# A feed-forward with two more hidden tiles through seven-product blocks, and its gate scaling on another engine

## What was changed

PLAIN goes from 4 to 2, so a layer has 20 blocks (9 and 11) where it had 18 (7 and 11). The gate's multiplication by the norm goes from POOL to DVE. DVE's order within a block, and the place of the third product in PE's order, are changed. The splits of the first two output weights of a half come after the last block's outputs, on ACT and DVE, where they were within it. What prepares a layer's first block is placed around the two plain tiles that are left.

```diff
@@ -29,7 +29,7 @@
 NCH = T // C
 SAMPLE = NCH - 1
 LEVELS = 6
-PLAIN = 4
+PLAIN = 2
 KQ = KD // 2
 SAMPLE_LEVELS = 3
 MEMT = 256
@@ -751,11 +751,6 @@
                 pool.wait_ge(sum_made, 4 * q + 3)
                 nc.gpsimd.tensor_tensor(a12, a12, a11, ALU.subtract).then_inc(sum_made, 1)
 
-            def gate_by_norm(l, q):
-                u = q - BLOCKS * l + PLAIN
-                pool.wait_ge(c12_made, q + 1)
-                nc.gpsimd.tensor_tensor(gate[:, u % 2, :], gate[:, u % 2, :], rstd, ALU.mult).then_inc(gate_normed, 1)
-
             def feed_forward(l):
                 for k in range(KD):
                     pool.wait_ge(h_ready, 2 * KD * l + k + 1)
@@ -769,7 +764,6 @@
                     for q in qs:
                         if q < qs[-1]:
                             weight_sums(q + 1)
-                        gate_by_norm(l, q)
 
             feed_forward(0)
             pool.wait_ge(h_ready, 2 * KD)
@@ -1500,11 +1494,11 @@
                 first = half == 0 and q == qs[0]
                 pe.wait_ge(gate_w_lo, q + 1)
                 of_product(0, weights(1, 0), stream(0, 0))
-                of_product(2, weights(1, 0, KQ), stream(KQ, 0))
                 pe.wait_ge(sums_lo, 2 * q + 1)
                 if first:
                     pe.wait_ge(t_lo, 4 * l + 1)
                 of_product(1, weights(3, 0), sums_of_stream(t2_parts))
+                of_product(2, weights(1, 0, KQ), stream(KQ, 0))
                 pe.wait_ge(sums_lo, 2 * q + 2)
                 if first:
                     pe.wait_ge(t_lo, 4 * l + 2)
@@ -1519,10 +1513,6 @@
             def feed_forward(l, norm, new_x):
                 w1 = first_three(norm + 1, new_x)
                 project_parts(w1, P, x_parts, KD)
-                for u in range(2, PLAIN):
-                    w = take_parts()
-                    for c in range(2):
-                        project_parts(w, c * P, x_parts, KD)
                 for half in range(2):
                     qs = blocks_of(l, half)
                     for q in qs:
@@ -1986,7 +1976,7 @@
                 n = block_at[q]
                 act.wait_ge(weights_in[n % RING], landed(n))
                 if q == qs[0]:
-                    act.wait_ge(tile_ready, units[split_at[ffn_split(l) + PLAIN - 2 + KD * half]][3])
+                    act.wait_ge(tile_ready, units[split_at[ffn_split(l) + (PLAIN + KD - 2 if half else 0)]][3])
                 else:
                     act.wait_ge(product[2], q)
                 f(weights_of(1, q, 0), block_ring(q)[:, :, 0:P], ACT.Copy).then_inc(gate_w_hi, 1)
@@ -2033,7 +2023,7 @@
                 for q in qs:
                     u = q - BLOCKS * l + PLAIN
                     act.wait_ge(product[0], q + 1)
-                    act.wait_ge(u2_made, q)
+                    act.wait_ge(c11_made, q)
                     f(p1_copy, product_sum(q, 0), ACT.Copy).then_inc(p1_copied, 1)
                     if q > qs[0]:
                         f_hi(l, half, q - 1)
@@ -2041,9 +2031,6 @@
                         high_gate_w(l, half, q + 1)
                         high_sums(l, half, q + 1, 0)
                         high_sums(l, half, q + 1, 1)
-                    else:
-                        high_weights()
-                        high_weights()
                     act.wait_ge(gate_normed, q + 1)
                     f(gate[:, u % 2, :], gate[:, u % 2, :], ACT.Silu).then_inc(gate_ready, 1)
                     if q + 1 < qs[-1]:
@@ -2078,19 +2065,17 @@
                     f(gate[:, u % 2, :], gate[:, u % 2, :], ACT.Silu).then_inc(gate_ready, 1)
                     tile[0] += 2
 
+                high_sums_of_stream(l, True)
                 silu(0)
-                for u in range(1, PLAIN):
-                    if u + 1 < PLAIN:
-                        high_weights()
-                    if u == PLAIN - 1:
-                        high_sums_of_stream(l, True)
-                        high_blocks_first(l, 0)
-                    silu(u)
+                high_blocks_first(l, 0)
+                silu(1)
                 high_sums_of_stream(l, False)
                 for half in range(2):
                     for part in range(2):
                         high_sums(l, half, blocks_of(l, half)[0], part)
                     block_outputs(l, half)
+                    high_weights()
+                    high_weights()
                     if half:
                         act.wait_ge(tile_free, tile[0])
                     else:
@@ -2610,28 +2595,28 @@
                     g = gate[:, (q - BLOCKS * l + PLAIN) % 2, :]
                     p1, p6, p2, p5, p7, p3, p4 = [product_sum(q, m) for m in range(7)]
                     dve.wait_ge(p1_copied, q + 1)
-                    dve.wait_ge(product[2], q + 1)
-                    v.tensor_tensor(g[:, 0:HALF], p2, p1_copy, ALU.add).then_inc(c11_made, 1)
-                    if q > qs[0]:
-                        f_of_block(l, half, q - 1)
-                    if q < qs[-1]:
-                        low_gate_w(q + 1)
                     dve.wait_ge(product[1], q + 1)
                     dve.wait_ge(c21_made, q)
                     v.tensor_tensor(u2, p6, p1_copy, ALU.add).then_inc(u2_made, 1)
+                    if q > qs[0]:
+                        f_of_block(l, half, q - 1)
+                    dve.wait_ge(product[2], q + 1)
+                    v.tensor_tensor(g[:, 0:HALF], p2, p1_copy, ALU.add).then_inc(c11_made, 1)
                     if q > qs[0]:
                         f_low(l, half, q - 1)
                     dve.wait_ge(product[3], q + 1)
                     dve.wait_ge(u2_made, q + 1)
                     v.tensor_tensor(u4, p5, u2, ALU.add).then_inc(u4_made, 1)
-                    if q == qs[-1]:
-                        low_weights()
+                    if q < qs[-1]:
+                        low_gate_w(q + 1)
                     dve.wait_ge(product[4], q + 1)
                     dve.wait_ge(u4_made, q + 1)
                     v.tensor_tensor(up[:, HALF:T], p7, u4, ALU.add).then_inc(c22_made, 1)
                     v.tensor_tensor(u2, p7, u2, ALU.add).then_inc(u3_made, 1)
                     dve.wait_ge(product[5], q + 1)
                     v.tensor_tensor(g[:, HALF:T], p3, u4, ALU.add).then_inc(c12_made, 1)
+                    dve.wait_ge(c12_made, q + 1)
+                    v.tensor_tensor(g, g, rstd, ALU.mult).then_inc(gate_normed, 1)
                     if q < qs[-1]:
                         low_sums(q + 1, 0)
                     dve.wait_ge(product[6], q + 1)
@@ -2662,9 +2645,7 @@
                     dve.wait_ge(tile_free, n + 2)
                     link(v.tensor_copy(hi, g))
                     v.tensor_tensor(lo, g, hi.bitcast(F32), ALU.subtract).then_inc(f_ready, 1)
-                    if u + 2 < PLAIN:
-                        low_weights()
-                    if u == PLAIN - 2:
+                    if u == 0:
                         low_sum_of_stream(4 * l + 1, t2_parts, y[:, KQ:KD, HALF:T])
                         low_sum_of_stream(4 * l + 2, t1_parts, y[:, 0:KQ, 0:HALF])
                         low_blocks_first(l, 0)
@@ -2674,6 +2655,8 @@
                     for part in range(2):
                         low_sums(blocks_of(l, half)[0], part)
                     block_outputs(l, half)
+                    low_weights()
+                    low_weights()
                     for c in range(KD):
                         if half:
                             n = ffn_in_end[KF * (l + 1) - 1] + c
```

## The program it belongs to

```python
mixed = jnp.concatenate([o_mix.astype(h.dtype), o_mem.astype(h.dtype)], axis=-1) @ w_out
h = h + rms_norm(mixed, W['g_post_mix'][l])
f = rms_norm(h, W['g_pre_ffn'][l]) @ W['w_ffn_in'][l]
f = (jax.nn.silu(f[..., :D_FF]) * f[..., D_FF:]) @ W['w_ffn_out'][l]
h = h + rms_norm(f, W['g_post_ffn'][l])
```

## The kernel as it stood

| | before |
|---|---|
| time, median of 3 runs | 1909.32 us (1905.07 to 1916.76) |
| the profiled execution: time, span | 1909.32 us, 1907.6 us |
| mean granted TensorE clock | 0.959 |
| busy: PE, DVE, ACT, POOL | 90%, 53%, 37%, 20% |
| matmuls of plain and output tiles (L874) | x3984, 541.3 us busy |
| matmuls of the blocks in arena_r (L1487) | x2592, 367.3 us busy |
| POOL gate by norm (L757) | x36, mean 2239 ns, 3% of the chain that ended last |

### Profiler output for the unedited kernel

The page is one execution under the profiler, slowest core; times in us unless marked ns, Lnnn a source line. Parts: engine busy times, 40 slices in busy tenths (PEclk is TensorE's granted clock), DMA queues, the critical chain, the costliest instruction groups (busy, mean ns, idle before and its releaser), DMA issues.

```text
span 1907.6 us, 37434 instructions
## 1 busy us (share of the span) xinstructions
PE 1709.4 (90%) x16574; PEld 1546.5 (81%) x16574; DVE 1004.4 (53%) x1415; ACT 702.4 (37%) x1189; POOL 374.2 (20%) x279
## 2 busy tenths in 40 slices
PE   7999998889788999999997999878878999999994
PEld 6677777689577988998897999755467999998894
DVE  3446224655435488168855555343136685288743
ACT  4225025333445334234423322445345343233322
POOL 0000015110000155046610000100001362166400
PEclk9999999999788999999999999879988999999997
DMA  8221130020334235544351521443842223233221
GB/s 295 78 70 52 56 100 5 3 58 4 121 93 165 89 120 171 197 145 153 124 162 56 194 68 34 135 133 102 197 127 94 71 79 92 82 89 89 94 78 50
DMA packets 210450, 196.84 MB, mean 103 GB/s; under 512 B 14328, under 2 KB 199800, under 8 KB 208880
## 3 DMA queue, kind: packets, MB, share of 16 engines
q1 hardware_dynamic: 205760, 175.46, 30.3%
q0 software_dynamic: 4528, 18.98, 2.8%
HBM read 175.44 MB, written 45.85 MB: 116 GB/s over the span
## 4 chain that ended last, share of the span: by engine, by line
PE 42%; DVE 11%; issue 7%; ACT 6%; POOL 4%; DMA 1%; DVEq 0%; SPq 0%; ACTq 0%; POOLq 0%
PE banks L874 27%; POOL qmem L757 3%; PE banks L1458 3%; PE banks L1487 3%; DVE qmem L2599 2%; PE banks L1218 2%; ACT arena_r L1992 2%; ACT arena L1816 2%; PE banks L839 1%; PE banks L1416 1%; PE banks L1325 1%; PE banks L1385 1%; ACT arena_r L2002 1%; DVE arena_r L2573 1%; DMA ring<-in_w_ffn_out 1%
## 5 line engine op out<-in xcount | busy, mean ns | idle before, releaser
L874 PE MATMUL banks<-arena_r 128*128 128x288 f32 x3984 | 541.3, 298 | 13.0 <-DVE arena_r L2509 12.9
L874 PEld LDWEIGHTS banks<-arena_r 128*128 128x128 f32 x3984 | 535.6, 190 | 15.3 <-issue 13.1
L1487 PE MATMUL banks<-arena_r 128*128 128x288 f32 x2592 | 367.3, 299 | 36.8 <-DVE arena_r L2573 35.7
L1487 PEld LDWEIGHTS banks<-arena_r 128*128 128x128 f32 x2592 | 351.2, 190 | 49.0 <-DVE arena_r L2573 47.8
L825 PE MATMUL banks<-arena,ring 128*128 128x288 f32 (+2 forms) x808 | 199.1, 408 | 0.9 <-ACT mkvt L1676 0.7
L825 PEld LDWEIGHTS banks<-arena,ring 128*128 128x128 f32 (+2 forms) x808 | 150.4, 187 | 48.5 <-issue 1.0
L2496 DVE TENSOR_TENSOR arena_r<-ring,arena_r 128x1408 fp32r<-128x1408 f32 (+2 forms) x48 | 84.5, 1764 | 146.9 <-ACT arena_r L1961 146.4
L1218 PE MATMUL banks<-consts,arena 128*128 128x128 f32 (+3 forms) x548 | 86.4, 303 | 41.9 <-DVE arena L2543 12.9
L1623 ACT ACTIVATE arena<-banks 128x576 f32<-128x576 f32 (+1 forms) x65 | 42.0, 648 | 221.1 <-PE banks L825 107.3
L2010 ACT ACTIVATE arena_r<-ring 128x1024 fp32r<-128x1024 f32 x72 | 75.9, 1059 | 124.2 <-POOL ring L750 76.1
L2573 DVE TENSOR_TENSOR arena_r<-ring,arena_r 128x1024 fp32r<-128x1024 f32 x72 | 115.5, 1609 | 8.8 <-ACT arena_r L2010 8.8
(11 more groups left out here) (281 smaller groups left out, 2411.7 us busy)
## 6 DMA issues: line engine op xcount, KB each, us to landing
ring<-in_w_ffn_in SPq DMA_DIRECT2D x88, 512.0 KB, 5.1
ring<-in_w_ffn_out SPq DMA_DIRECT2D x32, 704.0 KB, 4.6
out<-in_cache_win_g SPq DMA_DIRECT2D x16, 1016.0 KB, 7.7
ring<-in_a_w_in SPq DMA_DIRECT2D x10, 1024.0 KB, 5.1
arena<-in_cache_win_g SPq DMA_DIRECT2D x80, 128.0 KB, 6.2
arena<-h_scratch SPq DMA_DIRECT2D x4, 2304.0 KB, 9.3
arena<-in_cache_mem SPq DMA_DIRECT2D x16, 512.0 KB, 4.9
arena<-in_cache_win_g SPq DMA_DIRECT2D x16, 512.0 KB, 5.8
```

The source lines that it names most:

```text
L874: last = mm(banks[:, s + a, 0:HALF], w[i][:, k, c0:c0 + P], x[j][:, k, a * HALF:(a + 1) * HALF], start=(k == 0 and m == 0), stop=(k == nk ...
L1487: last = mm(banks[:, bank, 0:HALF], lhs(i, k), rhs(j, k), start=(k == i == j == 0), stop=(k == KQ - 1 and j == 1))
```

## On the chip

New time over old: 1.0162, so slower.

The changed kernel takes 1942.12 us (median of 4 runs, 1939.41 to 1945.12), the kernel before 1911.70 us (4 runs); the ratio is 1.0162, interval 1.0125 to 1.0199. It is slower by 30.4 us. The kernel before is measured anew with each comparison, so that its median differs a little from one to the next. The execution profiled of it is a fifth one and took 1946.99 us; its span is 1945.1 us. In the changed kernel L1481 is the matmuls of the blocks, L868 those of the plain and output tiles, L2558 DVE's split of a block's weight sums, L2481 its split of other weights.

A forecast was written before the change was run, and what follows sets the result against it. TensorE was taken to bound plain tiles and a half's first blocks, a loop through DVE, POOL and ACT the later blocks. The terms -48 + 27 + 16 + 3 = -2 us, leaning to a better pace, gave 1904 us, range 1880 to 1924.

The forecast's parts named there:

- TensorE waits some 5 us after each last block: After each half's last block: output weights split only then, TensorE idle some 5 us, then slower clock; four times, 27 us.
- The slower matmuls: Matmuls after the idle time behind each last block: 1.7 us by estimate for a slower clock, four times.
- A pace of 11.4 us a block: All blocks: estimated between 11.15 and 12.92 us; 20 blocks cost 228 us, 24 us less a layer, 48 in all.
- Removing POOL's multiplication: Later blocks' loop: POOL's 2.34 us leaves it, DVE takes the multiplication over for an estimated 0.8 us.
- stop competing with POOL: Blocks, stretch of the gate's multiplication: DVE, taking it over, no longer competes with POOL there; no separate size.
- The start of a layer's first block: Each layer's first block: hiding plain tiles lost, second product needs the sums; some 8 us more a layer, 16 in all.
- the 227 us of before: A layer's 18 blocks before; with two dropped plain tiles, about 227 + 25 = 252 us against 228 for 20 blocks.
- 3 us at the start of the second halves: Each second half's first block: its second product waits 1.6 us earlier in the order; 3 us in all.
- The strongest way to slower: Blocks: DVE, with the multiplication added, keeps the pace at 12.0 us; 40 blocks cost 24 us more, 1928 us.

## Review

### Why the prediction was wrong

The prediction was 1904 us, no change; measured were 1942.1 us against 1911.7 us, 1.6% slower. The main cause of the measured outcome: the splits of the first two output weights of each half stand behind the last block's outputs, so TensorE idles 5.05 us at each of the four places (20.2 us of waits that the kernel before doesn't have) and then runs slower for a moment. With that part alone undone the kernel took 1911.3 us, the time of before: it costs 29 to 31 us, and 24 us by the medians with four plain tiles. The other two parts nearly cancel: two plain tiles instead of four cost 12 to 18 us, the blocks' inside alone gains 11.4 us (1899.7 us). The prediction had this main cause at its size; what it had wrong are two other terms, which it set against it.

- *That TensorE waits some 5 us after each last block, and runs slower after it, 27 us in all.* Right. The wait is 5.05 us: the last product is over at 771.2, what its combination, SiLU, multiplication and ACT's part of the split take ends at 773.2, and ACT's weight split of 1.3 us and DVE's of 1.6 us later TensorE starts, at 776.3. The slower matmuls were put at 1.7 us a place, by an estimate; the 528 matmuls behind each wait took 1.5 to 2.8 us more, and behind one of them the next half's first block another 1.5 us. The whole came to 29.7 us in the feed-forwards. The chain ahead of the seam in the changed kernel, timeline of ACT and DVE:

```profile
771.81 0.76 DVE L2584 TENSOR_TENSOR qmem<-arena,qmem 128x576 f32<-128x576 f32 x1
772.61 0.68 ACT L2043 ACTIVATE arena_r<-qmem 128x576 fp32r<-128x576 f32 x1 [0.98 <-DVE qmem L2584]
773.20 2.62 ACT L1951 ACTIVATE arena_r<-ring 128x1408 fp32r<-128x1408 f32 x2
...
774.59 3.16 DVE L2481 TENSOR_TENSOR arena_r<-ring,arena_r 128x1408 fp32r<-128x1408 f32 x2 [0.51 <-ACT arena_r L1951]
```

- *A pace of 11.4 us a block, between the early blocks of before (11.15 us) and its later ones (12.92 us).* This term was mis-sized, and it is the first of two that failed: the pace is 11.83 us, and 40 blocks times 0.43 us are 17 us. The figure was a point between two readings and not the length of a loop. What set the pace is a loop that the change itself makes by putting the second product right behind the first, ahead of the third: five products (8.24 us), the combination of the sixth (0.46), the scaling (0.76), a wait for the sums (0.34) and their split (1.89) stand between a block's second product and the next one's, and with the gaps that is 11.82 us. The loop can be drawn from the two orders ahead of a run, but not its length: with the split at the 1.21 us that it takes by itself and no wait for the sums it would be about 10.8 us by estimate, less than TensorE's own 11.15 us; the rest is the wait for POOL's sum and the time in which POOL holds up DVE's split. With the third product put back ahead of the second and nothing else changed, the kernel in which only the blocks' inside is changed went from 1899.7 us (0.9947 of before) to 1880.3 us (0.9857 of before), and even then its pace was 11.57 us: a loop through DVE, POOL and ACT, without TensorE, bounds there. Removing POOL's multiplication, on which the prediction put the gain, gave 7 us by itself (1904.0 us), with a pace of 12.58 us. The larger gain is DVE's new order, which the prediction gave no term of its own: with it added the feed-forwards took another 22.9 us less, and TensorE's new order then took 17.6 us of that back. Nor did DVE stop competing with POOL, as the prediction had it: the scaling on DVE now meets POOL's fourth sum of weights, which in most blocks takes 1.92 us there instead of 1.29 us, and that in turn lengthens the split in the loop from 1.21 to 1.89 us.
- *The start of a layer's first block costs some 8 us more.* The second term that failed. TensorE is through with its plain tile at 649.9 and at the second block at 676.94: 27.1 us for a block of 11.83 us, a loss of 15.2 us. Before, the first block took 16.3 us against 11.15 us, a loss of 5.1 us, so the start costs 10.1 us more and not 8. But the sum left out those 5.1 us altogether: it took 20 blocks at the even pace and added 8 us, and the 227 us of before, from which it subtracted them, already held the start that lost 5.1 us. So 15.2 - 8 = 7.2 us a layer, 14.5 us in all, are missing, 10 of them from this slip of the books. The rest, 2 us a layer, is of the size of what DVE's preparation lost beside POOL's sums: two splits of 128x1152 in it took 2.42 and 2.41 us, where two such splits with POOL idle took 2.62 us together; that it is just this isn't shown.
- *3 us at the start of the second halves.* Right: there is a wait of 1.84 us before the second product, where it was 0.27 us before.

Put together, -2 + 17 + 14.5 = 29.5 us: with these two terms at their measured size the same sum comes to the measured difference, 30.4 us by the medians and 27.8 us in the feed-forwards. That it comes so close is in part luck, since the seams cost 2.7 us more than the sum had, and the second block of each half, at about 11.2 us, took less than the 11.83 us reckoned for it. The strongest way to slower that the prediction named, a pace of 12.0 us because DVE has the multiplication too, was near in size, but its cause wasn't DVE alone, and it was priced without the start of the layer.

### What to carry to other kernels

Work put behind the last step of a pipelined stretch, in queues that run in order, has nothing left to hide it, and it uncovers the tail of that step as well (3.0 and 2.0 of the 5.05 us here); work that prepares the next stretch belongs into the last step, where the engines have no next step to prepare. The pace of such a loop is to be worked out as the length of each cycle through the engines, TensorE's own products included, and with the lengths that operations have beside each other and not alone, before a number is taken between two readings. The order of the same work can be worth more than moving an operation to a faster engine: here DVE's order gained 22.9 us, TensorE's cost 17.6 us, and the move gained 9.3 us. When start losses are added to a sum, check that the number they are set against has none in it.

### What the runs showed of the hardware

TensorE's clock answers to such waits. In the changed kernel the 60 matmuls of a block's second to sixth product take 8.24 us; those that came after 8.99 us of idleness took 10.51 us. A shorter wait cost as much: in the kernel with only the blocks' inside changed the same 60 took 10.58 us after 3.78 us of idleness. Windows of the changed kernel (PE, PEld, DVE, ACT, POOL busy us; granted clock; DMA share; GB/s):

```profile
660.00:680.00 20.00, 15.00 (x95) 14.96 (x96) 13.83 (x16) 4.76 (x7) 5.18 (x4) 0.75 0.31 104
680.00:700.00 20.00, 19.59 (x148) 19.36 (x147) 18.34 (x25) 7.69 (x10) 11.57 (x8) 1.00 0.65 211
```

The granted clock is 0.75 on average in the stretch with the long wait, so partly at the lower of its levels, 1.2 GHz, and 1.00 (2.4 GHz) in the next. After the four waits of 5.05 us the same 528 matmuls took 72.00, 72.06, 73.38 and 72.19 us, against 70.5 to 70.9 us in the kernel before, which has no wait there; after the third of them the granted clock was 0.78 for 14 us. The Trainium skill's page "TensorE: Matmul & The Clock Gate" (What's actually happening) says that activity releases a throttle and names these two levels; the trace agrees.

DVE and POOL hold each other up where both operands of DVE's instruction are in SBUF. The split of 128x1024 takes 1.21 us by itself and 1.89 us beside POOL's sum of weights, and that sum takes 1.92 us beside DVE's scaling instead of 1.29 us. Timeline of POOL in the changed kernel:

```profile
882.17 1.29 POOL L750 TENSOR_TENSOR ring<-ring 128x512 f32<-128x512 f32 x1 [2.19 <-DVE arena_r L2550]
883.54 1.92 POOL L752 TENSOR_TENSOR ring<-ring 128x512 f32<-128x512 f32 x1
```

POOL's sum started at the moment of DVE's scaling, 883.54, and is longer by 0.63 us, about the scaling's 0.76 us; DVE's split, begun at 884.65 while that sum ran to 885.46, is longer by 0.68 us, about the 0.81 us of overlap. POOL's sum before it, begun at 882.17, took its 1.29 us although DVE's combination, which reads one operand from PSUM (banks), ran from 883.05. The Trainium skill's page "SBUF — State Buffer" (SBUF: two separate sides) says that a DVE instruction with two SBUF inputs and a GpSimd instruction that reads SBUF contend for a shared port pair, which the one that starts first holds to its end while the other is blocked; these rows agree. So the scaling, moved to DVE, still delays POOL's sum, and through it DVE's own next split: 0.68 us of the loop of 11.83 us, beside the 0.34 us for which the split waits for POOL's earlier sum by way of ACT.
